# Hybrid mixer and MoE block: table loads placed by hand, conv taps spread anew, x on ACT's queue, gate columns after the first projection tile

## The chip, the cores and the metric

One core of a Trainium2 chip runs the whole block. The metric is the device time of one execution in microseconds, as the median of several runs.

## The reference, cut to what matters

The block takes x of 512 tokens by 1024 columns, in float32. Its first half, the mixer, is what the change touches:

```
h    = RMSNorm(x);  p = h @ W_in
A    : q, k, v = SiLU(causal conv of width 4)  (4 heads x 128), q and k L2-normalised per head
       beta = sigmoid(b),  g = -exp(A_log) * softplus(a + dt_bias),  cumulative sums of g per chunk of 64
       chunked gated delta rule (triangular solve per chunk, then a scan over chunks), gated RMSNorm with SiLU(z)
B    : 512 channels: GLU -> causal depthwise conv of width 31 -> LayerNorm -> swish
x    = x + concat(A, B) @ W_out
x    = x + MoE(RMSNorm(x))      top 4 of 32 experts
out  = RMSNorm(x)
```

## The kernel before, in words

The program is written engine by engine, with semaphores between them; each engine runs its list strictly in order. The stages are: setup (x is loaded in four tiles of 128 tokens, normalised, turned into the eight pieces of `hT`), the projection slots with the delta rule worked in between them, the state scan with the output projection, the routing, and 32 experts or more visits whose weights stream through a ring.

**Setup.** SP issues the first x tile, six small parameter rows, the other three x tiles (L384) and then the 1 MB units of `W_in` into a ring of eight (L393). ACT issues the conv weights, the gate columns' weights `wab` and three small vectors (L723 to L727), and then, for each x tile, runs Square, Ln and Exp (L734 to L739). DVE scales the rows (L1056), PE turns them (L1714), ACT and DVE copy the eight pieces of `hT` (L748 and L1059). PE then waits for all eight pieces and multiplies the gate columns (L1717 to L1725), and only then begins the first projection tile.

**Slots.** A slot `s` on PE projects tile `s` of 128 columns, in eight steps `c` (L1889), into one of three PSUM banks. Tiles 0 to 7 are pairs for the conformer (value, gate), tiles 8 to 19 are q, k, v of the four heads, tiles 20 to 23 are z. Between the steps of a slot PE runs the small products of the gates, the column sums of squares `ssum` and the steps of the delta rule, at places given by `AT`. The other engines walk through the same slots, one or two behind:

- ACT, in slot `s`: the exponentials of the delta rule (`gdn(h, 0)`), the copies of tile `s - 1` (`tile_copy`), its tanh (`tile_tanh`), the normalisation factor of tile `s - 2` (`tile_rs`: Ln, then Exp, of the column sums), the scaled copies of keys and values (`gdn(h, 3)`).
- DVE, in slot `s`: the conformer's value tile (`cf_value`) in every other slot up to 8, the width-4 conv of q, k, v in three steps (`conv4`, L1133), SiLU (L1154), the normalisation (`norm`, L1163), the masks and subtractions of the delta rule (`level`, `level_x`), and in between the 4 x 31 taps of the conformer's depthwise conv (`tap(n)`, L1112: one tap is one pass over 512 columns). The lists `jobs` and `steps` are laced, one job after each step. All taps must be done before slot 20.
- POOL squares q and k for the column sums (L554) and masks the decays.

Delta rule slots come in threes for each head, from slot 12 on: steps 0 to 4, 5 to 9 and 10 to 15. I call them the first, second and third slot. The last one ends on PE with the products at L1862, which wait among others for the normalisation factor of the next head's k.

**Gates.** The gate columns' result is turned by `gates(0)` in slot 0; DVE and ACT make beta and g; `gates(1)` in slot 2 sums g on PE, and DVE (L1080 to L1087) and ACT (L763 to L767) finish the sums and exponentials before either enters its slots.

## Time and profile before

| | us |
|---|---|
| median of 3 runs | 1415.91 (1415.48 to 1416.41) |
| profiled execution, its own time | 1417.43 |
| span of its trace | 1415.7 |
| PE busy | 1248.4 (88%) |
| DVE busy | 676.5 (48%) |
| ACT busy | 221.5 (16%) |
| POOL busy | 320.6 (23%) |

The span is the time from the first to the last instruction that the trace holds. A busy share is a mean over stages with different limits, so each stage has to be looked at by itself. In the timelines, a row says when a group of instructions began, how long it took, on which engine and line; the bracket at its end says how long the engine sat idle ahead of it and what released it.

### The profile page before, as it was taken

The numbers are of one execution on the slowest core, as the hardware profiler recorded it, in microseconds if no ns is written. First come the engines' busy times: TensorE is split into PE (matmuls) and PEld (weight loads), VectorE is DVE, ScalarE is ACT, GpSimd is POOL, SyncE is SP. The second block draws the span as 40 slices with busy tenths as digits, with TensorE's granted clock in tenths as the row PEclk, the third lists the DMA queues.
The fourth block names the chain that finished last, engine by engine and source line by source line (L and its number), as shares of the span: only waits on it lengthen the run. The fifth ranks groups of instructions, "written<-read, shape, count | busy, mean of one in ns | idle before, by whom it ended". The sixth has DMA issues, their size and how long they took to land.

```text
span 1415.7 us, 32879 instructions
## 1 busy us (share of the span) xinstructions
PE 1248.4 (88%) x12814; PEld 534.1 (38%) x12815; DVE 676.5 (48%) x1360; ACT 221.5 (16%) x439; POOL 320.6 (23%) x432
## 2 busy tenths in 40 slices
PE   6989999999599999899989899788977878889992
PEld 3434444465324443333433333233332332333331
DVE  2797666343643355334444333335443334353428
ACT  3104535412200001000001100000010000000113
POOL 5001101000322224222223312222233222222321
PEclk9999999999899999999999999999999999999996
DMA  9211000042489999999999999999999999999996
GB/s 302 84 60 60 31 31 1 33 176 89 162 325 404 418 416 418 419 420 420 419 420 419 418 420 420 419 420 420 420 418 419 420 420 419 421 419 419 391 412 241
DMA packets 86446, 455.34 MB, mean 322 GB/s; under 512 B 16316, under 2 KB 26612, under 8 KB 37222
## 3 DMA queue, kind: packets, MB, share of 16 engines
q1 hardware_dynamic: 71766, 434.18, 75.2%
q0 software_dynamic: 11568, 18.92, 3.6%
q10 hardware_dynamic: 3072, 1.69, 0.5%
q8 instruction: 28, 0.46, 0.1%
q14 instruction: 12, 0.10, 0.0%
HBM read 445.02 MB, written 14.81 MB: 325 GB/s over the span
## 4 chain that ended last, share of the span: by engine, by line
PE 47%; DMA 38%; DVE 9%; ACT 3%; issue 2%; SPq 0%; DVEq 0%; POOL 0%; ACTq 0%; POOLq 0%
DMA ring<-in_w_gate_up_dram 37%; PE bank L2112 23%; PE bank L2166 8%; DVE dslots L1112 4%; PE bank L1963 4%; PE bank L1779 4%; PE bank L1774 2%; DVE hbuf L1679 1%; ACT L823 1%; DVE qkbuf L1133 1%; PE bank L2098 1%; PE bank L1928 1%; PE bank L1932 1%; PE bank L1847 0%; PE bank L1911 0%
## 5 line engine op out<-in xcount | busy, mean ns | idle before, releaser
L2112 PE MATMUL bank<-ring,wq 128*32 128x512 f32 x4992 | 572.4, 608 | 89.0 <-DMA ring<-in_w_gate_up_dram 86.8
L2112 PEld LDWEIGHTS bank<-ring,wq 128*32 128x32 f32 x4992 | 160.6, 112 | 460.5 <-issue 458.4
L2166 PE MATMUL bank<-dslots,intra 128*32 128x256 f32 x5056 | 282.3, 379 | 4.3 <-DMA dslots<-in_w_down_dram 4.2
L2166 PEld LDWEIGHTS bank<-dslots,intra 128*32 128x32 f32 x5056 | 164.6, 110 | 129.6 <-issue 28.7
L1492 DVE TENSOR_REDUCE small<-bank 128x4 f32<-128x8 f32 x33 | 5.4, 165 | 434.8 <-PE bank L2076 434.8
L1000 ACT ACTIVATE zrows<-intra 128x1024 f32<-128x1024 f32 x31 | 32.8, 1058 | 825.3 <-DVE intra L1585 825.3
L1779 PE MATMUL bank<-hbuf,ring 128*128 128x512 f32 x320 | 154.4, 625 | 0.0
L616 POOL COPY idx_in<-idx 128x4 int32 (+1 forms) x32 | 11.9, 370 | 584.1 <-DVE wq L1470 562.8
L1557 DVE STREAM_TRANSPOSE wq<-bank 128x512 f32<-128x512 f32 x124 | 77.8, 684 | 72.2 <-PE bank L2112 72.2
L621 POOL DMA_INDIRECT wq<-xn_rows,idx_in x82 | 101.1, 1234 | 44.3 <-POOL idx_in L616 28.0
L626 POOL DMA_INDIRECT y_rows<-rows,idx_out x79 | 81.0, 1026 | 54.4 <-POOL idx_out L616 26.1
L1112 DVE SCALAR_TENSOR_TENSOR dslots<-dslots,small 128x512 f32<-128x512 f32 x120 | 86.3, 757 | 0.7
L1779 PEld LDWEIGHTS bank<-hbuf,ring 128*128 128x128 f32 x320 | 59.1, 195 | 63.4 <-issue 60.4
L1470 DVE STREAM_TRANSPOSE wq<-wq 128x1024 f32<-128x1024 f32 x31 | 63.4, 2046 | 10.3 <-DMA wq<-xn_rows,idx_in 10.3
L1963 PE MATMUL bank<-ring,dslots 128*128 128x512 f32 x128 | 60.7, 608 | 1.4 <-DVE dslots L1244 1.4
L994 ACT ACTIVATE rows<-bank,small 128x256 f32<-128x256 f32 x124 | 48.5, 474 | 73.9 <-PE bank L2166 73.9
L633 POOL DMA_DIRECT2D spare<-in_gdn_dt_bias_dram x93 | 51.9, 565 | 0.1
L1597 DVE SCALAR_TENSOR_TENSOR intra<-zrows,intra 128x1024 f32<-128x1024 f32 x31 | 38.0, 1225 | 17.9 <-PE bank L2166 17.3
L1578 DVE TENSOR_TENSOR zrows<-wq,small 128x256 f32<-128x256 f32 x124 | 44.1, 418 | 0.0
L1461 DVE TENSOR_SCALAR rows<-slot_no,small 128x512 bf16<-128x512 bf16 x136 | 39.1, 350 | 9.8 <-DVE place L1496 9.4
L1578 DVE TENSOR_TENSOR intra<-wq,small 128x256 f32<-128x256 f32 x124 | 43.1, 410 | 0.0
L554 POOL TENSOR_TENSOR sqbuf<-qkbuf 128x512 f32<-128x512 f32 x8 | 10.9, 1361 | 129.7 <-DVE qkbuf L1154 129.7
(294 smaller groups left out, 891.8 us busy)
## 6 DMA issues: line engine op xcount, KB each, us to landing
ring<-in_w_gate_up_dram SPq DMA_DIRECT2D x254, 1024.0 KB, 24.3
dslots<-in_w_down_dram SPq DMA_DIRECT2D x124, 1024.0 KB, 26.5
ring<-in_w_in_dram SPq DMA_DIRECT2D x12, 1024.0 KB, 11.8
ring<-in_w_out_dram SPq DMA_DIRECT2D x4, 1024.0 KB, 4.9
ring<-in_w_down_dram SPq DMA_DIRECT2D x4, 1024.0 KB, 23.7
dslots<-y_rows SPq DMA_DIRECT2D x2, 2048.0 KB, 19.9
rows<-in_x_dram SPq DMA_DIRECT2D x4, 512.0 KB, 6.1
hbuf<-in_x_dram SPq DMA_DIRECT2D x4, 512.0 KB, 5.1
```

The costliest lines, as they stand in the source:

```text
L621: pool.indirect_dma_start(out=xg[:, g, :], out_offset=None, in_=xn_q, in_offset=bass.IndirectOffsetOnAxis(ap=numbers[:, g:g + 1], axis=0), ...
L626: pool.indirect_dma_start(out=y_q, out_offset=bass.IndirectOffsetOnAxis(ap=numbers[:, g:g + 1], axis=0), in_=y[:, g, :], in_offset=None, b ...
L633: pool.dma_start(spare[0:1, k * H:(k + 1) * H], gdn_dt_bias[0:1, :]).then_inc(done, 16)
L994: ins = A(yb[:, g, :], bank[4 + g // 2][:, (g % 2) * QD:(g % 2 + 1) * QD], ACT.Copy, scale=gates[:, bass.ds(stage * GROUPS + g, 1)])
L1112: own.mark(V.scalar_tensor_tensor(out=cacc[:, j, :], in0=ubuf[:, j, k:k + SEQ], scalar=PT[:, j, k:k + 1], in1=cacc[:, j, :], op0=ALU.mult, ...
L1470: V.transpose(xT.rearrange("p g (c s) -> p g c s", c=KC), xg.rearrange("p g (r c) -> p g c r", c=KC)).then_inc(xt_ready, 1)
L1557: V.transpose(hidT[:, g, :, :].rearrange("p h (c s) -> p h c s", c=KC), bank[g][:, :].rearrange("p (h r c) -> p h c r", h=2, c=KC)).then_i ...
L1578: V.tensor_tensor(out[:, g, :].rearrange("p (b s) -> p b s", b=KC), hidT[:, g, half, :].rearrange("p (b s) -> p b s", b=KC), bias.to_broad ...
L1779: ins = M(bank_of(s)[:, :], unit_ap(u)[:, c, half * P:(half + 1) * P], hT[:, c, :], start=(c == 0), stop=(c == KC - 1))
L1963: ins = M(pair[half][:, :], lhs, w, start=(kc == 0), stop=(kc == KC - 1))
L2112: ins = M(bank[g][GROUP * j:GROUP * (j + 1), :], x[:, g, c * GROUP:(c + 1) * GROUP], w[:, :, j * QD:(j + 1) * QD], start=(c == 0), stop=(c ...
L2166: ins = M(b[GROUP * j:GROUP * (j + 1), col:col + QD], actT[:, g, c * GROUP:(c + 1) * GROUP], w[:, cc, j * QD:(j + 1) * QD], start=(c == 0 ...
```

## The change

- SP no longer issues x tiles 1 to 3; ACT does, behind the conv weights.
- PE begins tile 0 as soon as its first piece of `hT` is there, and waits piece by piece. The gate columns follow behind tile 0, `gates(0)` moves to slot 1.
- DVE's and ACT's ends of the gate sums move into slot 2, between taps.
- ACT asks for the Ln table ahead of each wait for column sums, and for the tanh table behind each Exp.
- The number of taps in each slot changes: 8 instead of 9 in slots 2 and 3, 10 instead of 11 in slots 4 to 8, 5 instead of 6 in slots 9 to 11, and 3, 6 and 8 instead of 2, 6 and 6 in the first, second and third slot of the delta rule.

```diff
             sp.dma_start(xr[:, 0, :], x2d[0:P, :]).then_inc(x_in[0], 16)
...
-            for t in range(1, T):
-                sp.dma_start(xr[:, t, :], x2d[t * P:(t + 1) * P, :]).then_inc(x_in[t], 16)
...
             act.dma_start(prow[0:TAPS, :], cf_dw_w[0]).then_inc(param_in, 16)
+            for t in range(1, T):
+                act.dma_start(xr[:, t, :], x2d[t * P:(t + 1) * P, :]).then_inc(x_in[t], 16)
             act.dma_start(wab, win[:, :, OFF_BA:OFF_BA + 2 * H]).then_inc(gate_in, 16)
...
-            act.wait_ge(gsum_done, 1)
-            act.wait_ge(gc_ready, 1)
-            own.mark(A(eg, gc, ACT.Exp))
-            own.mark(A(kts, kts, ACT.Exp))
-            A(gtB, view(bank[4], 128, 2, TH), ACT.Exp).then_inc(ab_act, 1)
+            def gate_exps():
+                act.wait_ge(gsum_done, 1)
+                act.wait_ge(gc_ready, 1)
+                own.mark(A(eg, gc, ACT.Exp))
+                own.mark(A(kts, kts, ACT.Exp))
+                A(gtB, view(bank[4], 128, 2, TH), ACT.Exp).then_inc(ab_act, 1)
...
                 n = 2 * a + b
+                act.preload_act_table_set("natural_log_exp_and_others")
                 act.wait_ge(ssum_done, n + 1)
                 v = sq[n % 2]
                 own.mark(A(v, bank[3 + b][:, :], ACT.Ln, bias=epst, scale=0.25))
                 own.settle()
                 A(v, v, ACT.Exp, scale=-0.5).then_inc(rs_ready, 1)
+                act.preload_act_table_set("exp_and_others")
...
             def conf_rstd():
 
+                act.preload_act_table_set("natural_log_exp_and_others")
                 act.wait_ge(var_done, 1)
                 own.mark(A(csum, MEAN_BANK[:, :], ACT.Ln, bias=epst, scale=1.0 / CF))
                 own.settle()
                 A(csum, csum, ACT.Exp, scale=-0.5).then_inc(crs_ready, 1)
+                act.preload_act_table_set("exp_and_others")
...
                     tile_tanh(s - 1)
+                if s == 2:
+                    gate_exps()
...
-            dve.wait_ge(gsum_done, 1)
...
-            dve.wait_ge(ab_act, 3)
-            V.tensor_tensor(ge, beta, eg, ALU.mult).then_inc(ga_ready, 1)
+            def gate_sums():
+                dve.wait_ge(gsum_done, 1)
+                own.mark(V.tensor_copy(gc, view(bank[4], 64, T, H)))
+                own.settle()
+                own.mark(V.tensor_tensor(kts, view(bank[4], 96, T, H), gc, ALU.subtract))
+                own.settle()
+                dve.sem_inc(gc_ready, 1)
+
+            def gate_key():
+                dve.wait_ge(ab_act, 3)
+                V.tensor_tensor(ge, beta, eg, ALU.mult).then_inc(ga_ready, 1)
...
                     steps = [0, 1, 2, 3]
-                    jobs = [lambda: conv4(p, 0), lambda: (conv4(p, 1), tap(1), conv4(p, 2)), lambda: silu(p),
-                            lambda: (norm(s - 2), tap(1))]
+                    jobs = [lambda: conv4(p, 0), lambda: (conv4(p, 1), tap(1), conv4(p, 2)),
+                            lambda: (tap(1), silu(p)), lambda: (norm(s - 2), tap(1))]
+                elif 5 in steps:
+                    jobs = [lambda: (tap(1), conv4(p, 0)), lambda: (tap(1), conv4(p, 1)),
+                            lambda: (conv4(p, 2), tap(1)), lambda: (silu(p), tap(1)),
+                            lambda: (tap(1), norm(s - 2), tap(1))]
                 elif steps:
                     jobs = [lambda: (tap(1), conv4(p, 0)), lambda: (tap(1), conv4(p, 1)),
-                            lambda: (conv4(p, 2), tap(1)), lambda: (silu(p), tap(1)),
-                            lambda: (norm(s - 2), tap(1)), lambda: tap(1)]
+                            lambda: (tap(1), conv4(p, 2), tap(1)), lambda: (silu(p), tap(1)),
+                            lambda: (tap(1), norm(s - 2), tap(1)), lambda: tap(1)]
                 elif s > Q0:
-                    jobs = [lambda: tap(2), lambda: conv4(p, 0), lambda: tap(1), lambda: conv4(p, 1),
+                    jobs = [lambda: tap(1), lambda: conv4(p, 0), lambda: tap(1), lambda: conv4(p, 1),
                             lambda: tap(1), lambda: conv4(p, 2), lambda: tap(1), lambda: silu(p),
-                            lambda: norm(s - 2), lambda: tap(1)]
-                elif s >= 2:
-                    jobs = [lambda: tap(9 if s < 4 else 11)]
+                            lambda: tap(1), lambda: norm(s - 2)]
+                elif s == 2:
+                    jobs = [lambda: tap(2), gate_sums, lambda: tap(2), gate_key, lambda: tap(4)]
+                elif s == 3:
+                    jobs = [lambda: tap(8)]
+                elif s >= 4:
+                    jobs = [lambda: tap(10)]
...
-            pe.wait_ge(h_act, KC // 2)
-            pe.wait_ge(h_dve, KC // 2)
-            pe.wait_ge(gate_in, 48)
...
+            def gate_columns():
+                pe.wait_ge(gate_in, 48)
...
                 for c in range(KC):
+                    if s == 0 and c % 2 == 0:
+                        pe.wait_ge(h_act, c // 2 + 1)
+                    elif s == 0:
+                        pe.wait_ge(h_dve, c // 2 + 1)
                     proj(s, c)
-                    if s == 0 and c == 1:
+                    if s == 0 and c == KC - 1:
+                        gate_columns()
+                    if s == 1 and c == 2:
                         gates(0)
```

Three places show how the instructions move. The line numbers of the changed kernel differ from those of the kernel before, so the same work carries another number.

PE, from the last turning of x to the second projection tile. L1714 turns x, L1723 are the gate columns, L1779 the projection, L1738 is `gates(0)`. Before:

```order
L1714 MATMUL bank7<-consts,rows 128x128
L1723 MATMUL bank3<-hbuf,small 8x512 [waits gate_in,h_dve,h_act]
L1723 MATMUL bank3<-hbuf,small 8x512 x7
L1779 MATMUL bank0<-hbuf,ring 128x512 [waits slot_in0] x2
L1738 MATMUL bank4<-small,convbuf 128x8 [waits fold_ready,ab_copied]
L1738 MATMUL bank4<-small,convbuf 128x8 x3
L1779 MATMUL bank0<-hbuf,ring 128x512 [waits slot_in0] x6
L1779 MATMUL bank1<-hbuf,ring 128x512 [waits slot_in1] x8
```

The same place in the changed kernel, where L1794 is the projection, L1737 the gate columns and L1753 `gates(0)`:

```order
L1794 MATMUL bank0<-hbuf,ring 128x512 [waits slot_in0,h_act]
L1794 MATMUL bank0<-hbuf,ring 128x512 [waits slot_in0,h_dve]
L1737 MATMUL bank3<-hbuf,small 8x512 [waits gate_in]
L1737 MATMUL bank3<-hbuf,small 8x512 x7
L1794 MATMUL bank1<-hbuf,ring 128x512 [waits slot_in1] x3
L1753 MATMUL bank4<-small,convbuf 128x8 [waits fold_ready,ab_copied]
L1753 MATMUL bank4<-small,convbuf 128x8 x3
L1794 MATMUL bank1<-hbuf,ring 128x512 [waits slot_in1] x5
```

The gate columns went behind the eight matmuls of tile 0 (two of them are shown), each of which now has its own wait for a piece of `hT`.

ACT, slot 10: the copies and tanh of k's tile and the normalisation factor of q's. L813 is tanh, L823 Ln, L825 Exp, L785 and L792 the next tile's copies. Before:

```order
L813 ACTIVATE convbuf<-qkbuf 128x512 [waits silu_ready,conv_ready]
L823 ACT_TABLE_LOAD
L823 ACTIVATE sqbuf<-bank3,consts 128x512 [waits ssum_done]
L825 ACT_TABLE_LOAD
L825 ACTIVATE sqbuf<-sqbuf 128x512 [waits act_self]
L785 ACTIVATE convbuf<-bank1 128x512 [waits conv_ready,proj_done]
L792 ACTIVATE vbuf<-bank1,small 128x512
```

And after, where L811 is tanh, L822 Ln, L824 Exp, L783 and L790 the copies:

```order
L811 ACTIVATE convbuf<-qkbuf 128x512 [waits silu_ready,conv_ready]
L819 ACT_TABLE_LOAD
L822 ACTIVATE sqbuf<-bank3,consts 128x512 [waits ssum_done]
L824 ACTIVATE sqbuf<-sqbuf 128x512 [waits act_self]
L825 ACT_TABLE_LOAD
L783 ACTIVATE convbuf<-bank1 128x512 [waits conv_ready,proj_done]
L790 ACTIVATE vbuf<-bank1,small 128x512
```

There are two loads in either; the second one moved from ahead of Exp to behind it.

DVE, the end of a second slot of the delta rule and the first step of the third. L1154 is SiLU, L1112 a tap, L1168 `level`, L1163 `norm`, L1173 `level_x`. Before:

```order
L1154 SCALAR_TENSOR_TENSOR qkbuf<-convbuf,qkbuf 128x512 [waits tanh_ready]
L1112 SCALAR_TENSOR_TENSOR dslots<-dslots,small 128x512 [waits dve_self]
L1168 TENSOR_TENSOR dslots<-bank5,dslots 128x256 [waits p_done]
L1163 SCALAR_TENSOR_TENSOR qkbuf<-qkbuf,sqbuf 128x512 [waits rs_ready]
L1112 SCALAR_TENSOR_TENSOR dslots<-dslots,small 128x512 [waits dve_self] x2
L1173 TENSOR_TENSOR dslots<-dslots,bank7 128x256 [waits xx_done]
```

And after, with L1161, L1119, L1175, L1170 and L1180 in their places:

```order
L1161 SCALAR_TENSOR_TENSOR qkbuf<-convbuf,qkbuf 128x512 [waits tanh_ready]
L1119 SCALAR_TENSOR_TENSOR dslots<-dslots,small 128x512 [waits dve_self]
L1175 TENSOR_TENSOR dslots<-bank5,dslots 128x256 [waits p_done]
L1119 SCALAR_TENSOR_TENSOR dslots<-dslots,small 128x512 [waits dve_self]
L1170 SCALAR_TENSOR_TENSOR qkbuf<-qkbuf,sqbuf 128x512 [waits rs_ready]
L1119 SCALAR_TENSOR_TENSOR dslots<-dslots,small 128x512 [waits dve_self]
L1180 TENSOR_TENSOR dslots<-dslots,bank7 128x256 [waits xx_done]
```

One of the two taps that followed the norm now stands ahead of it.

## Rows read from the trace of the kernel before

**Rows 1.** Table of stages: length, busy us (instructions) by engine, PEclk, DMA share, GB/s.

```profile
22.50:98.80 76.30, 76.30 (x204) 35.28 (x200) 57.17 (x96) 9.82 (x18) 0.00 (x0) 1.00 0.40 126
...
560.00:1320.00 760.00, 668.08 (x8048) 259.10 (x8044) 310.16 (x625) 61.99 (x120) 201.60 (x246) 0.98 1.02 419
```

**Rows 2.** Timeline of setup on SP and ACT; the last two: unit 0 of W_in.

```profile
1.91 2.47 ACTq L725 DMA_DIRECT2D small<-in_gdn_dt_bias_dram  x1
3.45 1.30 SPq L384 DMA_DIRECT2D rows<-in_x_dram  x3
7.05 1.06 ACT L734 ACTIVATE zrows<-rows 128x1024 f32<-128x1024 f32 x1 [4.90 <-issue]
9.09 1.06 ACT L734 ACTIVATE zrows<-rows 128x1024 f32<-128x1024 f32 x1 [0.33 <-DMA rows<-in_x_dram]
16.19 2.42 ACT L748 ACTIVATE hbuf<-bank,small 128x512 f32<-128x512 f32 x4 [2.19 <-PE bank L1714]
...
L393 SPq DMA_DIRECT2D ring<-in_w_in_dram x1: 434/434/434, 4.8 to 4.8; - x1
...
DMA to landing us min/median/max: 10.6/10.6/10.6
```

**Rows 3.** Timeline of PE: the gate columns and the first projection tile.

```profile
18.96 3.60 PE L1723 MATMUL bank<-hbuf,small 128*8 128x512 f32 x16 [2.21 <-ACT hbuf L748]
22.49 1.98 PE L1779 MATMUL bank<-hbuf,ring 128*128 128x512 f32 x4
```

**Rows 4.** Table of stages, during the gate columns; columns as in rows 1.

```profile
19.00:22.00 3.00, 3.00 (x16) 0.45 (x16) 0.00 (x0) 0.00 (x0) 2.00 (x11) 0.50 1.16 289
```

**Rows 5.** Timeline of PE: projections and sums up to the first delta slot.

```profile
57.78 41.08 PE L1779 MATMUL bank<-hbuf,ring 128*128 128x512 f32 x95
103.17 2.08 PE L1796 MATMUL bank<-sqbuf,consts 128*128 128x512 f32 x2 [4.31 <-POOL sqbuf L554]
105.04 8.38 PE L1779 MATMUL bank<-hbuf,ring 128*128 128x512 f32 x16
...
123.70 0.69 PE L1818 MATMUL bank<-qkbuf 128*64 128x64 f32 x16 [2.51 <-DVE qkbuf L1163]
124.31 3.31 PE L1779 MATMUL bank<-hbuf,ring 128*128 128x512 f32 x4
```

**Rows 6.** Timeline of DVE: twenty taps, and the norm of the first q.

```profile
59.10 13.33 DVE L1112 SCALAR_TENSOR_TENSOR dslots<-dslots,small 128x512 f32<-128x512 f32 x20
...
112.32 0.69 DVE L1163 SCALAR_TENSOR_TENSOR qkbuf<-qkbuf,sqbuf 128x512 f32<-128x512 f32 x1 [3.25 <-ACT sqbuf L825]
```

**Rows 7.** Timeline of ACT: loads and Ln in a second delta slot, third's end.

```profile
182.45 1.28 ACT L823 ACT_TABLE_LOAD   x1
183.75 0.69 ACT L823 ACTIVATE sqbuf<-bank,consts 128x512 f32<-128x512 f32 x1
184.45 1.28 ACT L825 ACT_TABLE_LOAD   x1
...
203.20 0.60 ACT L848 ACTIVATE rows<-bank 128x512 f32<-128x512 f32 x1 [2.32 <-PE bank L1865]
```

**Rows 8.** Timeline of DVE: the norm in the same second slot.

```profile
186.41 0.69 DVE L1163 SCALAR_TENSOR_TENSOR qkbuf<-qkbuf,sqbuf 128x512 f32<-128x512 f32 x1 [1.17 <-ACT sqbuf L825]
```

**Rows 9.** Timeline of PE: third slots of the second and the third head.

```profile
188.93 0.68 PE L1847 MATMUL bank<-dslots 64*64 64x64 f32 x16 [1.81 <-DVE dslots L1173]
189.54 3.68 PE L1779 MATMUL bank<-hbuf,ring 128*128 128x512 f32 x4
...
201.02 1.09 PE L1862 MATMUL bank<-rows,dslots 64*64 64x128 f32 x16 [1.08 <-ACT sqbuf L825]
...
240.44 1.09 PE L1862 MATMUL bank<-rows,dslots 64*64 64x128 f32 x16 [1.08 <-ACT sqbuf L825]
```

**Rows 10.** DMA queues from 24 to 25 us: packets, MB, share; q10 ACT, q1 SP.

```profile
q10 hardware_dynamic: 78, 0.30, 77.8%
q1 hardware_dynamic: 83, 0.08, 24.1%
```

More of the change, by code:

```diff
@@ L1079, in _ @@
                                    op0=ALU.mult, op1=ALU.mult).then_inc(g_ready, 1)
-            dve.wait_ge(gsum_done, 1)
-            own.mark(V.tensor_copy(gc, view(bank[4], 64, T, H)))
-            own.settle()
-            own.mark(V.tensor_tensor(kts, view(bank[4], 96, T, H), gc, ALU.subtract))
-            own.settle()
-            dve.sem_inc(gc_ready, 1)
-            dve.wait_ge(ab_act, 3)
-            V.tensor_tensor(ge, beta, eg, ALU.mult).then_inc(ga_ready, 1)
+            def gate_sums():
[8 more added lines that the diff above has]
+                V.tensor_tensor(ge, beta, eg, ALU.mult).then_inc(ga_ready, 1)
             def cf_value(j):
@@ L1716, in _ @@
                         ins.then_inc(x_turned, 1)
-            pe.wait_ge(h_act, KC // 2)
-            pe.wait_ge(h_dve, KC // 2)
-            pe.wait_ge(gate_in, 48)
-            for r in range(2):
-                for j in range(4):
-                    c = 4 * r + j
-                    ins = M(bank[3][GROUP * j:GROUP * j + 2 * H, :], wab[:, c, :], hT[:, c, :], start=(r == 0),
-                            stop=(r == 1), skip_group_check=True)
-            ins.then_inc(ab_done, 1)
+            def gate_columns():
+                pe.wait_ge(gate_in, 48)
+                for r in range(2):
+                    for j in range(4):
+                        c = 4 * r + j
+                        ins = M(bank[3][GROUP * j:GROUP * j + 2 * H, :], wab[:, c, :], hT[:, c, :], start=(r == 0),
+                                stop=(r == 1), skip_group_check=True)
+                ins.then_inc(ab_done, 1)
             def bias_turn():
```

## The prediction, made before the changed kernel ran

> **What bounds the kernel now.** I read the table of stages first, then the timelines of PE, DVE and ACT up to 285 us, then the chain of waits, and last the packets of the two DMA queues. In the expert stage the DMA queues are the bound: from 560 to 1320 us their share is 1.02 at 419 GB/s, while PE is busy for 668 of the 760 us [rows 1]. The first loads of that stage are released by semaphores that PE and DVE raise at the end of the mixer. So the stage begins when the mixer ends, and a microsecond saved ahead of it moves everything behind it. The question is what the mixer's front, 0 to 285 us, loses.
>
> There the projections on PE run without a gap, at full clock, from 22.5 to 98.8 us: PE is busy 76.30 of 76.30 us [rows 1]. Behind that PE waits for others: 4.31 us for the squares of the first q tile, 2.51 us for the second norm [rows 5], and then, in the delta rule, 1.81 and 1.08 us in the three slots of the second head [rows 9], with the first head's like them. Some of these waits cost twice: after them the same matmuls take up to twice as long. After the 2.21 us wait ahead of the gate columns [rows 3] the granted clock reads 0.50, the 1.2 GHz level, from 19 to 22 us [rows 4].
>
> **Part by part: the start.** Three x loads leave SP, where they took 1.30 us to issue, and are issued by ACT ahead of its first Square. That Square starts at 7.05, because ACT was issuing until then, and the next one waits 0.33 for x [rows 2]. I take 1.30 us more issue and no wait for x: the setup chain on ACT ends 0.97 later. Bounds: 0.33 earlier (the 2.47 us that one small load's issue takes [rows 2] is a stall that absorbs the new ones), or some 4 us later (first rival). On SP the weight units are issued 1.30 earlier; unit 0 landed at 4.8 + 10.6 = 15.4 [rows 2].
>
> The first tile no longer waits for all eight pieces of h and the gate columns. Its first piece is ready one copy after 16.19, 2.42 / 4 = 0.6 us [rows 2], so at 16.8 + 0.97 = 17.8, against 22.5 now [rows 3]. A piece is two matmul rows of 41.08 / 95 = 0.43 us [rows 5], 0.86 in all, and two pieces arrive every 0.6 us, one from ACT and one from DVE, so the tile does not starve. Tile 0 takes 8 x 0.86 = 6.9 us. The gate columns move behind it and cost 16 rows. They took 3.60 us at half clock; behind dense work I take 1.8. Start: 22.5 - 17.8 - 1.8 = **2.9 us** earlier. The small gate products keep their number; the gate sums and exponentials put about 0.9 us between the first taps on DVE. That hides behind PE: DVE's second value tile needs four tiles and the gate columns and products, 17.8 + 1.8 + 4 x 6.9 + about 2, so 49, and without the products DVE would be there a little earlier. Without that cover they cost 0.9.
>
> **The stretch to the first delta slot.** DVE has ten taps fewer before the first delta slot: 73 + 18 = 91 now, 66 + 15 = 81 after. A tap takes 13.33 / 20 = 0.67 us [rows 6], which makes 6.7 us. In each of the two norm slots the norm waits 3.25 us for ACT [rows 6]. One of the two table loads in that chain goes, and one tap is put into the wait, which leaves 3.25 - 1.3 - 0.67 = 1.3. Against this, the new load behind the Exp stands ahead of the next tile's copy on ACT, and the next conv waits for that copy: 1.3 for the load and 1.2 for two copies, against 1.3 of norm and tap on DVE, make 1.2 us in one slot; in another the conv waits about 0.5 for PE's tile. PE's 76.3 us are ten and a half tiles, 72.5, and 3.8 of small products; so tile 7 ends at 17.8 + 1.8 + 8 x 6.9 + 3.8 = 78.6, and with 0.6 for its tanh DVE has its last value tile at 79.2. From there come 25 taps and 9 conv steps at 0.67, 0.6 for the value tile, 3.2 for three silus and two norms, and waits of 4.3 (1.3 + 1.3 + 1.2 + 0.5): DVE ends its second norm near 110.
>
> PE asks for that norm after 76.3 us as now, up to the square's wait, and then 121.2 - 103.2 = 18.0 us less the 2.5 that the low clock costs there (below): 17.8 + 1.8 + 76.3 + 15.5 = 111.4. So PE becomes the bound, with 1.4 us to spare on DVE. What PE gains beyond the start: the wait of 4.31; the two matmul rows behind it at 2.08 instead of about 1; sixteen rows at 8.38 instead of 16 x 0.43 = 6.9; the wait of 2.51; and four rows at 3.31 instead of 1.98 [rows 3, 5]. Together 4.31 + 1.0 + 1.5 + 2.51 + 1.3 = **10.6 us**. With the start, 13.5.
>
> **The delta slots.** Of the two table loads in the chain from tanh to norm factor, the change takes one off, not both. The load ahead of Ln comes behind the same slot's tanh, on an engine that works in order, and that tanh ends just where the load begins, at 182.45 [rows 7]. So Ln starts as late as now. The load between Ln and Exp, 1.28 us from 184.45 [rows 7], goes: the norm factor is ready 1.3 us earlier.
>
> In the second slot of three the norm on DVE waits 1.17 us now [rows 8]. After, one of the two taps that followed it stands ahead of it and fills that wait. The norm moves 0.6 up and the step behind it 1.3 up. PE's matmul that waits for that step 1.81 us then waits 0.5, and I take it that the four rows behind it run at 1.98 as four rows do at full clock [rows 3], instead of 3.68 [rows 9]: 1.3 + 1.7 = 3.0. In the third slot two taps are new. One delays v's last conv step by 0.67, and with it tanh, load, Ln and Exp; the load that went gives 1.3 back. PE's wait of 1.08 for the Exp [rows 9] shrinks to about 0.4: 0.7. So 3.7 for each three slots, twice: **7.4 us**. In the third such group DVE now has taps where it had few, which eats the gain of its second slot; its third slot has none, and the wait of 1.08 goes: **1.1 us**. In the third slots the extra load behind the Exp is followed by a wait of ACT for PE, 2.32 us now [rows 7], so I cost it at nothing; without that cover it costs 1.3 a time. The conformer's own norm loses one load, but PE is busy beside it: nothing.
>
> **Sum.** 2.9 + 10.6 + 7.4 + 1.1 = 22.0 us. The profiled execution took 1417.43 us around a span of 1415.7, so about 1395.4 of its own; the median of the runs is 1415.91, so **1394 us**.
>
> **A price that page and row state differently.** From the tanh's end to Ln, with a load between, the trace has 1.3 us: the load starts at 182.45, Ln at 183.75, and nothing is idle [rows 7]. The Trainium skill, in "ScalarE: Activation LUTs", section "What ACT_TABLE_LOAD costs", gives about 2.66 us for every switch, of which 1.38 are a drain. By it the factor would be ready 1.4 us earlier still; PE's own work then caps the gain at 0.4 in two slots, and the sum would be 22.8, so 1393. The trace shows no drain beside these loads, and I keep 1.3.
>
> **Rivals.** First, ACT's queue holds ACT back. The load issued behind the gate columns' weights took 2.47 us to issue [rows 2]. If that was a wait for the queue to drain, it now waits for x too. x and unit 0, 3 MB, are in by 15.4, so x alone is in near 10; two more slow issues follow, and the first Square starts near 12.5 instead of 8.35. That is 4 us: **1398**. What the 2.47 us waited for, no row tells, so this is the likeliest of the rivals.
>
> Second, the delta slots gain nothing, because the two new taps and the load behind the Exp fill what the removed load freed, and PE's clock still falls in the same place. For it: the fillings stand on the same two in-order engines as the chain. Against it: the waits that they go into are in the rows [rows 7, 8]. The front's 13.5 and the 1.1 remain: **1401**.
>
> Third, better than forecast: ACT's stall absorbs the new issues, and the wait of 0.4 goes too: **1391**.
>
> Fourth, no change, **1416**: the expert stage is bound by DMA anyway, and gives the time back if its loads do not start earlier. Against it: their releases come from the mixer.
>
> Fifth, slower: x starves on its own queue behind the weight units. The last Square needs x near 13; each microsecond later costs one, and from 35 on the change loses. If the eight units of 1 MB went first, x would land near 39 (3 MB took until 15.4), which gives **1420**. Against it: where both queues had work, from 24 to 25 us, they moved 78 and 83 packets, and the ACT queue's were the larger ones, 0.30 MB against 0.08 [rows 10].
>
> **How the numbers follow.** A difference under 0.2%, 2.8 us, counts as none. Forecast (1391 to 1396.5) 0.58, ACT's queue 0.17, no gain in the slots 0.12, better 0.06, no change 0.03, slower 0.04. The first four are faster: 0.93. The range reaches from 1389 to 1402: it takes in the first four with their bounds, and leaves out the last two and the tails.
>
> **What would show it.** The first Square near 8.3 and the first projection matmul near 17.8; the gate columns at full clock in about 1.8 us; no PE wait of over 1 us up to the first delta slot; one load, not two, between tanh and norm factor; a second group of three delta slots that is 3.7 us shorter; the expert stage of the same length, 22 us earlier. A first Square past 11, a half-clock stretch left in the second delta slots, or DVE ending its second norm after PE asks for it would make the forecast wrong.

## The result, and the profile after

The changed kernel takes 1405.42 us (median of 4 runs, 1405.13 to 1405.8), the kernel before 1415.70 (4 runs on the same chip, 1414.98 to 1416.41). The ratio is 0.9923 with a 95% interval of 0.9908 to 0.9937. So the change is faster, as forecast, but by 10.3 us where 22 were forecast. The profiled execution took 1405.8 us around a span of 1404.1. In spans the gain is 1415.7 - 1404.1 = 11.6 us, and that is what the rows below divide up. It is 1.3 more than in the medians, because the profiled execution of the kernel before (1417.43) lay 1.7 above its median and that of the changed kernel 0.4.

Where it came from, and where some of it went back, is read off from where the same instruction of PE starts in both traces:

| PE starts | before | after | gain so far |
|---|---|---|---|
| gate columns and the start of tile 0 both paid (below) | 22.49 | 21.80 | 0.7 |
| first delta product (L1818, now L1833) | 123.70 | 113.57 | 10.1 |
| first step of the first delta slot (L1847, now L1862) | 133.83 | 122.93 | 10.9 |
| second head's first product | 165.95 | 152.35 | 13.6 |
| third head's first product | 206.75 | 190.15 | 16.6 |
| fourth head's first product | 246.16 | 232.91 | 13.25 |
| first expert matmul | 389.91 | 377.89 | 12.0 |
| end of the span | 1415.7 | 1404.1 | 11.6 |

The first line counts 19.89 for the first projection and the 1.91 us of gate columns that now follow it. Up to the third head the gain grows; there 3.35 us are lost, and 1.6 more by the end.

**The start.** The timeline of ACT (start, length, engine and line; ACTq is ACT issuing a DMA):

```profile
1.46 1.36 ACTq L722 DMA_DIRECT2D rows<-in_x_dram  x3
2.85 0.46 ACTq L723 DMA_DIRECT2D small<-in_w_in_dram  x1
3.33 5.96 ACTq L724 DMA_DIRECT2D small<-in_gdn_dt_bias_dram  x1
...
10.74 1.06 ACT L731 ACTIVATE zrows<-rows 128x1024 f32<-128x1024 f32 x1 [8.60 <-issue]
```

The issue behind the gate columns' weights, 2.47 us in [rows 2], now takes 5.96. The first Square starts at 10.74 instead of 7.05. The idle time before it is put down to "issue": ACT had not finished issuing. PE's timeline:

```profile
19.89 7.13 PE L1794 MATMUL bank<-hbuf,ring 128*128 128x512 f32 x16 [0.70 <-ACT hbuf L745]
26.96 1.91 PE L1737 MATMUL bank<-hbuf,small 128*8 128x512 f32 x16
98.00 1.02 PE L1811 MATMUL bank<-sqbuf,consts 128*128 128x512 f32 x2
113.57 0.69 PE L1833 MATMUL bank<-qkbuf 128*64 128x64 f32 x16
122.93 0.68 PE L1862 MATMUL bank<-dslots 64*64 64x64 f32 x16 [0.77 <-DVE dslots L1225]
```

The gate columns take 1.91 us against 3.60 [rows 3]. The waits of 4.31 and 2.51 [rows 5] are gone: 98.00 and 113.57 carry no bracket. A new one, 0.77 for a DVE step, stands at 122.93. The longest entry of PE's waits from 15 to 300 us (total, times, longest):

```profile
PE bank L1862 <- DVE dslots L1180: 5.7, 4, 3.2
```

**The third head.** One wait of 3.2, in the third head's second slot (the eighth delta slot), is most of that entry, and it is longer than any there was before in the delta slots, where [rows 9] have 1.81. PE's timeline around it, and the table of stages (columns as in rows 1) for the rows behind it:

```profile
136.84 0.68 PE L1862 MATMUL bank<-dslots 64*64 64x64 f32 x16 [0.88 <-DVE dslots L1180]
174.64 0.68 PE L1862 MATMUL bank<-dslots 64*64 64x64 f32 x16 [1.12 <-DVE dslots L1180]
184.43 1.09 PE L1877 MATMUL bank<-rows,dslots 64*64 64x128 f32 x16 [0.47 <-ACT sqbuf L824]
214.53 0.68 PE L1862 MATMUL bank<-dslots 64*64 64x64 f32 x16 [3.21 <-DVE dslots L1180]
215.14 3.62 PE L1789 MATMUL bank<-ring,hbuf 128*128 128x512 f32 x4
```

```profile
214.50:218.70 4.20, 4.17 (x21) 2.04 (x22) 2.07 (x4) 0.00 (x0) 0.00 (x0) 0.60 0.01 4
```

After the wait four rows take 3.62 us, at a granted clock of 0.60 over the stretch, so mostly at the 1.2 GHz level; at full clock they take 1.98. I call such rows half-clock rows. DVE, ACT and POOL, each from its own timeline, show why the step came so late:

```profile
206.65 1.28 ACT L819 ACT_TABLE_LOAD   x1
207.95 0.69 ACT L822 ACTIVATE sqbuf<-bank,consts 128x512 f32<-128x512 f32 x1
208.67 0.63 ACT L824 ACTIVATE sqbuf<-sqbuf 128x512 f32<-128x512 f32 x1
```

```profile
209.02 0.42 DVE L1175 TENSOR_TENSOR dslots<-bank,dslots 128x256 f32<-128x256 f32 x1
209.36 1.20 DVE L1119 SCALAR_TENSOR_TENSOR dslots<-dslots,small 128x512 f32<-128x512 f32 x1
210.47 1.75 DVE L1170 SCALAR_TENSOR_TENSOR qkbuf<-qkbuf,sqbuf 128x512 f32<-128x512 f32 x1
212.15 1.75 DVE L1119 SCALAR_TENSOR_TENSOR dslots<-dslots,small 128x512 f32<-128x512 f32 x1
214.06 0.42 DVE L1180 TENSOR_TENSOR dslots<-dslots,bank 128x256 f32<-128x256 f32 x1 [0.16 <-DVE dslots L1119]
```

```profile
208.52 1.48 POOL L551 TENSOR_TENSOR sqbuf<-qkbuf 128x512 f32<-128x512 f32 x1 [7.74 <-DVE qkbuf L1161]
209.97 1.71 POOL L573 TENSOR_TENSOR dslots<-dslots 128x512 f32<-128x512 f32 x1
211.75 1.59 POOL L576 TENSOR_TENSOR dslots<-dslots 128x512 f32<-128x512 f32 x1
```

ACT did what was planned: one load ahead of Ln, none between Ln and Exp, and the factor was there at 209.3. But the tap before the norm, the norm and the tap behind it took 1.20, 1.75 and 1.75 us where such an instruction takes 0.7. Each started while POOL was working, and each ended 0.54 to 0.56 us after POOL's instruction ended: 210.56 against 210.00, 212.22 against 211.68, 213.90 against 213.34. L1175, which has one operand in PSUM, ran inside the same POOL square (L551) at its usual 0.42. POOL's last two instructions here are the sums for the conformer's mean, which the change did not touch. It only put three more taps into this slot. The trace of the kernel before already had the price of such a meeting, DVE's row and then POOL's:

```profile
135.11 1.19 DVE L1112 SCALAR_TENSOR_TENSOR dslots<-dslots,small 128x512 f32<-128x512 f32 x1
```

```profile
134.27 1.48 POOL L554 TENSOR_TENSOR sqbuf<-qkbuf 128x512 f32<-128x512 f32 x1 [6.16 <-DVE qkbuf L1154]
```

This tap too started inside the square and ended 0.55 us after it.

**The rest.** Between 560 and 1320 us nothing changed against [rows 1]:

```profile
560.00:1320.00 760.00, 669.97 (x8056) 263.23 (x8051) 311.07 (x633) 62.00 (x120) 197.04 (x240) 0.98 1.01 419
```

From the first expert matmul to the end it is 1026.2 us, before 1025.8. So the time saved ahead of that stage does arrive at the end, but for 0.4.

### The profile page after: what moved, and what is told of

The parts are those of the page before. It is cut to its first block, busy times and chain, and to the rows that moved or that the text cites. A ratio compares the mean times of both kernels' runs of the same rounds, so it can differ in the third digit from the quotient of the medians.

```text
span 1404.1 us, 32886 instructions
## 1 busy us (share of the span) xinstructions
PE 1245.5 (89%) x12814; PEld 541.4 (39%) x12815; DVE 679.3 (48%) x1360; ACT 221.9 (16%) x439; POOL 322.0 (23%) x432
## 4 chain that ended last, share of the span: by engine, by line
PE 53%; DMA 34%; DVE 7%; issue 2%; ACT 2%; ACTq 1%; POOL 0%; SPq 0%; DVEq 0%; POOLq 0%
DMA ring<-in_w_gate_up_dram 34%; PE bank L2133 25%; PE bank L2187 9%; PE bank L1794 5%; PE bank L1984 4%; DVE dslots L1119 3%; PE bank L1789 2%; DVE hbuf L1694 1%; PE bank L1862 1%; PE bank L1869 1%; PE bank L2119 1%; PE bank L1949 1%; PE bank L1953 1%; PE bank L1932 1%; PE bank L2097 0%
## 5 line engine op out<-in xcount | busy, mean ns | idle before, releaser
L2133 PEld LDWEIGHTS bank<-ring,wq 128*32 128x32 f32 x4992 | 168.8, 112 | 452.4 <-issue 448.5
L1794 PE MATMUL bank<-hbuf,ring 128*128 128x512 f32 x320 | 148.5, 604 | 0.7 <-ACT hbuf L745 0.7
L1119 DVE SCALAR_TENSOR_TENSOR dslots<-dslots,small 128x512 f32<-128x512 f32 x120 | 89.8, 780 | 0.7 <-DVE small L1088 0.2
L1794 PEld LDWEIGHTS bank<-hbuf,ring 128*128 128x128 f32 x320 | 57.3, 190 | 59.9 <-issue 56.5
L1485 DVE STREAM_TRANSPOSE wq<-wq 128x1024 f32<-128x1024 f32 x31 | 63.6, 2051 | 10.2 <-DMA wq<-xn_rows,idx_in 10.2
L551 POOL TENSOR_TENSOR sqbuf<-qkbuf 128x512 f32<-128x512 f32 x8 | 11.8, 1472 | 122.2 <-DVE qkbuf L1161 122.2
## 6 DMA issues: line engine op xcount, KB each, us to landing
ring<-in_w_in_dram SPq DMA_DIRECT2D x12, 1024.0 KB, 10.3
```

The source lines that it names most:

```text
L1119: own.mark(V.scalar_tensor_tensor(out=cacc[:, j, :], in0=ubuf[:, j, k:k + SEQ], scalar=PT[:, j, k:k + 1], in1=cacc[:, j, :], op0=ALU.mult, ...
L1485: V.transpose(xT.rearrange("p g (c s) -> p g c s", c=KC), xg.rearrange("p g (r c) -> p g c r", c=KC)).then_inc(xt_ready, 1)
L1794: ins = M(bank_of(s)[:, :], unit_ap(u)[:, c, half * P:(half + 1) * P], hT[:, c, :], start=(c == 0), stop=(c == KC - 1))
L2133: ins = M(bank[g][GROUP * j:GROUP * (j + 1), :], x[:, g, c * GROUP:(c + 1) * GROUP], w[:, :, j * QD:(j + 1) * QD], start=(c == 0), stop=(c ...
```

## Experiments

All are edits of the changed kernel. The runs of before beside them had medians of 1417.03 (first four), 1417.47 (next four) and 1416.65 us (last two), above the 1415.70 next to which the changed kernel was timed. So ratios to before are compared, and what they can't resolve is read from the traces. "Expert start" is the first expert matmul, 389.91 before and 377.89 after.

**1. x back on SP**, behind the parameter loads, and off ACT.

```diff
+            for t in range(1, T):
+                sp.dma_start(xr[:, t, :], x2d[t * P:(t + 1) * P, :]).then_inc(x_in[t], 16)
...
-            for t in range(1, T):
-                act.dma_start(xr[:, t, :], x2d[t * P:(t + 1) * P, :]).then_inc(x_in[t], 16)
```

> The changed kernel with the three x loads back on SP, behind the parameter loads; all else as changed. Theory A (the x loads hold up ACT's own issues, and with them the first Square, which came at 10.74): ACT is done with issuing near 6.3, the first Square is at 7.05 as before, the first copy of h near 16.2, the first projection matmul near 16.9 instead of 19.89, and the time about 1402.4. Rival B (x on its own queue is worth its stall, because x lands sooner): the first Square is early but the later ones wait for x, the first projection is no earlier than 19.5, and the time is 1405 or more.

Ratio 0.9899 (0.9883 to 0.9916), 1403.0 us. ACT's timeline, then PE's:

```profile
1.92 2.50 ACTq L724 DMA_DIRECT2D small<-in_gdn_dt_bias_dram  x1
7.02 1.06 ACT L731 ACTIVATE zrows<-rows 128x1024 f32<-128x1024 f32 x1 [4.87 <-issue]
```

```profile
16.87 7.13 PE L1794 MATMUL bank<-hbuf,ring 128*128 128x512 f32 x16
```

Theory A holds: 16.87 against 19.89, 3.0 us. The move of x alone cost that. The start's other part, gate columns behind tile 0 and a wait by the piece, is worth 22.49 - (16.87 + 1.90) = 3.7 us by itself. The expert start is only 1.9 earlier, at 376.0: the lead is 3.05 up to the third head (187.10 against 190.15) and 2.07 behind its wait of 3.21, which is there as before and has a longer half-clock stretch behind it. The trace is of an execution of 1404.87 us, the longest of four (the shortest took 1401.29), so it shows this gain at its smallest.

**2. wab last on ACT's queue.**

```diff
-            act.dma_start(wab, win[:, :, OFF_BA:OFF_BA + 2 * H]).then_inc(gate_in, 16)
             act.dma_start(dtb, gdn_dt_bias[0:1, :].to_broadcast([P, H])).then_inc(gate_in, 16)
...
             act.dma_start(normcol, gdn_norm_w.rearrange("o p -> p o")).then_inc(late_in, 16)
+            act.dma_start(wab, win[:, :, OFF_BA:OFF_BA + 2 * H]).then_inc(gate_in, 16)
```

> The changed kernel with x still on ACT's queue, but the gate columns' weights (wab, 1024 packets of 32 bytes) issued last there, behind the three small loads. Theory A (the issue that stands behind wab waits until its packets are through, and these stand behind x): no issue takes over 1 us, ACT is done with issuing near 5, the first Square is near 6 when x's first tile is in, later Squares wait for x at most a little, the first projection comes near 15.5 to 16.5, and the time is 1401 to 1402. Rival B (any issue behind 1.5 MB of x on a queue waits for room): one of the small issues still takes some 5 us, the first Square stays past 10, and the time is 1405.

Ratio 0.9904 (0.9887 to 0.992), 1403.31 us; expert start 377.44. ACT's timeline, then PE's:

```profile
1.46 1.32 ACTq L722 DMA_DIRECT2D rows<-in_x_dram  x3
2.82 0.57 ACTq L723 DMA_DIRECT2D small<-in_gdn_dt_bias_dram  x1
3.41 0.91 ACTq L724 DMA_DIRECT2D small<-in_gdn_a_log_dram  x1
...
4.95 0.72 ACTq L726 DMA_DIRECT2D small<-in_w_in_dram  x1
5.77 1.06 ACT L731 ACTIVATE zrows<-rows 128x1024 f32<-128x1024 f32 x1 [3.62 <-DMA rows<-in_x_dram]
```

```profile
16.27 1.09 PE L1729 MATMUL bank<-consts,rows 128*128 128x128 f32 x8 [1.01 <-DVE rows L1060]
17.75 7.13 PE L1794 MATMUL bank<-hbuf,ring 128*128 128x512 f32 x16 [0.38 <-ACT hbuf L745]
```

The same 1.5 MB of x stand ahead on the queue, and no issue takes over 0.91 us. So it is not x as such that blocks, but an issue behind wab. Rival B falls. With x ahead of it wab itself lands later, 10.8 us after its issue instead of 7.4. But ACT is not held until wab has landed: in the changed kernel the issue ends at 9.29 and wab lands at 2.85 + 10.8 = 13.7, in the kernel before at 4.39 and 1.46 + 7.4 = 8.9. Whether it waits for room on the queue or for a part of wab's packets is not shown. The start was slower than I expected, 17.75 and not 16.5, because now the last turn waits, through DVE and ACT's Squares, for x: the first Square is five us earlier than in the changed kernel, and the first projection only 2.1. Of these 2.1 the expert start keeps 0.45: the wait of 3.21 in the third head is there, with still longer half-clock rows behind it.

**3. POOL's sums elsewhere**, ahead of the mask and the square of slots Q0 + 7 and Q0 + 10.

```diff
+                if s == Q0 + 7:
+                    pool.wait_ge(norm_ready, 4)
                     pool.wait_ge(cacc_ready, 2)
                     own.mark(nc.gpsimd.tensor_tensor(csum, cacc[:, 0, :], cacc[:, 1, :], ALU.add))
+                if s == Q0 + 10:
+                    pool.wait_ge(norm_ready, 6)
                     own.settle()
                     pool.wait_ge(cacc_ready, 3)
                     nc.gpsimd.tensor_tensor(csum, csum, cacc[:, 2, :], ALU.add).then_inc(csum_ready, 1)
...
-                if s == MEAN_AT:
```

> The changed kernel with POOL's two sums for the conformer's mean moved from the end of the eighth delta slot to the fourth delta slot and the start of the seventh; the same taps. Theory A (a DVE instruction with two SBUF inputs that starts while POOL works waits for POOL's end, and this is what made the norm and the last tap 1.75 us each): norm and tap take 0.7 again, PE's wait of 3.21 in the eighth delta slot falls to about 1, the four rows behind it take 1.98 instead of 3.62, and the time is 1401.5 (between 1401 and 1403). Rival B (the three added taps of that slot are what made it late): the wait stays near 3 and the time at 1405.

Ratio 0.9896 (0.988 to 0.9913), 1402.0 us; expert start 374.18. DVE's timeline at the same norm, and PE's:

```profile
209.41 1.19 DVE L1122 SCALAR_TENSOR_TENSOR dslots<-dslots,small 128x512 f32<-128x512 f32 x1
210.53 0.68 DVE L1173 SCALAR_TENSOR_TENSOR qkbuf<-qkbuf,sqbuf 128x512 f32<-128x512 f32 x1
211.13 0.74 DVE L1122 SCALAR_TENSOR_TENSOR dslots<-dslots,small 128x512 f32<-128x512 f32 x1
```

```profile
212.50 0.68 PE L1865 MATMUL bank<-dslots 64*64 64x64 f32 x16 [1.12 <-DVE dslots L1183]
213.12 1.98 PE L1792 MATMUL bank<-ring,hbuf 128*128 128x512 f32 x4
```

Nothing on DVE was changed, and norm and tap went from 1.75 to 0.68 and 0.74. The tap that meets the square, which still stands there, stayed at 1.19. PE's wait fell from 3.21 to 1.12 and the half-clock rows went: the third head is 3.8 us shorter. Theory A holds.

**4. Three taps earlier.**

```diff
                 elif s >= 4:
-                    jobs = [lambda: tap(10)]
+                    jobs = [lambda: tap(13 if s == 5 else 10)]
```

> The changed kernel with three more taps in slot 5 (13), so that three are left in the eighth delta slot instead of six; POOL's sums stay. Theory A (POOL's sums delay DVE): the taps no longer meet them, but the norm still does and ends between 210.6 and 212.3; PE's wait of 3.21 falls to between 0 and 1.4, and the time is 1401.5 to 1404. Rival B (tap count alone): the wait falls by 3 x 0.67 = 2.0 to 1.2, with half-clock rows left or not, 1401.8 to 1403.4; it tells little against A, but shows what the taps' place is worth. If slot 5's added taps delay the first delta slot, the first pair of delta products comes later than 113.57.

Ratio 0.9881 (0.9865 to 0.9898), 1400.27 us; expert start 372.76. DVE's timeline:

```profile
208.84 0.78 DVE L1170 SCALAR_TENSOR_TENSOR qkbuf<-qkbuf,sqbuf 128x512 f32<-128x512 f32 x1 [0.26 <-ACT sqbuf L824]
209.82 0.42 DVE L1180 TENSOR_TENSOR dslots<-dslots,bank 128x256 f32<-128x256 f32 x1 [0.20 <-PE bank L1869]
...
211.33 1.32 DVE L1140 SCALAR_TENSOR_TENSOR vbuf<-convbuf,small,vbuf 128x512 f32<-128x512 f32 x1 [0.61 <-ACT vbuf L790]
```

Better than either theory: PE's wait is gone altogether, and here DVE's step waits for PE. The norm waited 0.26 for ACT's Exp, met only the last 0.24 of the square (which ended at 209.08), took 0.78, and ran ahead of the first sum; v's conv step met the second sum instead (1.32), where PE waits for nothing. POOL's square took 1.04 instead of 1.48: no tap was running when it began, as the one behind SiLU is in the changed kernel. The three taps cost nothing in slot 5, where DVE waited 2.07 us for a tile: the first delta product still came at 113.61.

**5. No preloads.**

```diff
-                act.preload_act_table_set("natural_log_exp_and_others")
...
-                act.preload_act_table_set("exp_and_others")
```

(in both places, the tiles' norm and the conformer's)

> The changed kernel without its four table preloads, so that a load stands between Ln and Exp again; all else as changed. Theory A (each norm's factor comes 1.28 later, and that is on the path in the first norms and in the third slots, while in the second slots the tap that meets POOL's square ends no earlier than the Exp anyway): the two first norms end 2.6 later, PE's first delta product waits some 2.4 us and runs some rows at half clock, the third slots' wait grows from 0.47 to 1.8, the second slots change by 0.2 only; in sum 7 to 11 us, 1412 to 1416. Rival B (the load behind the Exp delays the next copies by as much as the other one held up the Exp): no wait grows by more than 0.3, and the time stays at 1404 to 1407.

Ratio 0.9966 (0.9952 to 0.998), 1412.8 us; expert start 385.18, 7.3 later than with them. PE's timeline:

```profile
114.74 0.69 PE L1829 MATMUL bank<-qkbuf 128*64 128x64 f32 x16 [1.21 <-DVE qkbuf L1166]
...
149.26 1.09 PE L1873 MATMUL bank<-rows,dslots 64*64 64x128 f32 x16 [1.75 <-ACT sqbuf L823]
150.29 1.50 PE L1876 MATMUL bank<-dslots,kbg 64*128 64x64 f32 x16
151.72 2.07 PE L1790 MATMUL bank<-hbuf,ring 128*128 128x512 f32 x2
```

The third slots' wait grows from 0.47 to 1.75, by 1.28, one load exactly. Theory A holds; the first norm's wait was smaller than expected, 1.21 and not 2.4. In each of the first two heads the load costs more than its own length, some 3.1 us: the rows behind the longer wait run at half clock (1.50 and 2.07 above, 1.11 and 1.13 in the changed kernel). The load behind the Exp is covered.

**6. The taps of before.**

```diff
-                elif s == 3:
-                    jobs = [lambda: tap(8)]
-                elif s >= 4:
-                    jobs = [lambda: tap(10)]
+                elif s >= 3:
+                    jobs = [lambda: tap(9 if s < 4 else 11)]
```

(and the other slots' lists as before, with gate sums and gate key left between the taps)

> The changed kernel with the taps where the kernel before had them (9, 9, 11 and 6 a slot, and the order of the delta slots); preloads, x queue, gate columns as changed. Theory A (ten taps fewer ahead of the first delta slot are what lets PE run into it without a wait): the second norm on DVE ends about 6 us later, PE's first delta product waits 4 to 6 us with half-clock rows behind it; the third head gets its 4.5 us back because its second slot has three taps again; 1406 to 1409. Rival B (the preloads alone made the front faster): no wait there over 2 us, and with the third head's loss gone the time is near 1400.

Ratio 0.9899 (0.9883 to 0.9916), 1403.03 us; expert start 374.59, 3.3 earlier than the changed kernel. PE's timeline:

```profile
117.14 0.69 PE L1827 MATMUL bank<-qkbuf 128*64 128x64 f32 x16 [2.21 <-DVE qkbuf L1170]
```

Both theories missed. The front is slower, but by 117.14 - 113.57 = 3.6 us and with a wait of 2.2, not 4 to 6. The third head then gives back more than that: the fourth head's first product comes at 230.76 instead of 232.91. As the change placed them, the new tap counts cost more than they brought: 2.15 us up to there. The other 1.15 of the 3.3 come behind the slots (see below).

**7. x on SP and three taps earlier** (edits 1 and 4 together).

> The changed kernel with x back on SP and three more taps in slot 5, three fewer in the eighth delta slot. If the two losses are independent, the start's 3.0 and the third head's 5.0 add up: first projection near 16.9, the eighth delta slot without a PE wait over 0.5, 1397 to 1398.5. If DVE becomes the bound ahead of the first delta slot once PE starts earlier (its second norm ended only 0.2 us ahead of PE's product), part of the start's gain is lost there as a wait of 1 to 3 us: 1399 to 1401.

Ratio 0.9857 (0.9841 to 0.9873), 1397.23 us; first projection 16.91, expert start 369.46. PE's waits from 15 to 300 us, the two on DVE's steps:

```profile
PE bank L1862 <- DVE dslots L1180: 2.3, 3, 0.9
...
PE bank L1862 <- DVE dslots L1225: 0.5, 1, 0.5
```

The two losses add up: 3.3 us against edit 4 alone at the expert start, and no new wait ahead of the first delta slot.

**8. With wab last and the sums moved as well** (edits 1 to 4, x on SP).

> As the run before it, with the gate columns' weights issued last on ACT's queue and POOL's two sums moved to the fourth and the seventh delta slot as well. The first Square near 6, but the second waits for x, which lands near 9: the first projection near 16.3 to 16.9. The sums no longer meet the norm and v's first conv step of the ninth delta slot: 0 to 0.7. So 0 to 1.2 us under the run before it, about 1397. Rival: the earlier sums meet taps on the path of the fourth and seventh delta slots, and the time is above that run's.

Ratio 0.9863 (0.9847 to 0.988), 1398.26 us; expert start 370.13. Nothing more came of it. ACT's timeline has the reason for the start: with no long issue left, x's landing is the bound.

```profile
5.48 1.06 ACT L734 ACTIVATE zrows<-rows 128x1024 f32<-128x1024 f32 x1 [3.33 <-DMA rows<-in_x_dram]
...
9.43 1.06 ACT L734 ACTIVATE zrows<-rows 128x1024 f32<-128x1024 f32 x1 [2.24 <-DMA rows<-in_x_dram]
```

The first projection came at 17.29. And once the taps are out of the way, the sums at their old place delay nothing that PE waits for.

**9 and 10. The tap in the second slots.** It is taken from ahead of the norm and put to the end of the third slots, in the kernel of run 7 and in the changed kernel.

```diff
-                            lambda: (tap(1), norm(s - 2), tap(1))]
+                            lambda: (norm(s - 2), tap(1))]
...
-                            lambda: (tap(1), norm(s - 2), tap(1)), lambda: tap(1)]
+                            lambda: (tap(1), norm(s - 2), tap(1)), lambda: tap(2)]
```

> As the kernel with x on SP and three taps in slot 5, and in the second delta slots the tap ahead of the norm is taken away and put to the end of the third slots, where DVE waits 2.1 us for PE anyway. Theory A (that tap starts while POOL squares, takes 1.19 instead of 0.7, and so makes the norm late): the norm is some 0.6 earlier, PE's waits of 0.88 in the second slots of the first two heads fall under 0.35, and the time is 1.0 to 1.8 us lower, near 1395.5 to 1396.5. Rival B (the norm waits for POOL's square with or without that tap): the waits stay over 0.7, the time as it was.

> The changed kernel with that tap's move alone (x on ACT's queue, ten taps in slot 5). In the eighth delta slot one tap fewer stands ahead of the mean. Theory A: the waits of 0.88 and 1.12 fall under 0.5, and the wait of 3.21 in the eighth delta slot by about 1 to 1.2 (the tap of 1.20 that met POOL's square goes); 3 us or more in sum, 1401 to 1403. Rival B: the two waits stay, the wait of 3.21 falls by at most 0.7, 1404 to 1406.

Ratios 0.986 (0.9843 to 0.9876) and 0.9889 (0.9872 to 0.9905), 1396.18 and 1400.64 us. PE's timeline of the second of them, then DVE's:

```profile
136.81 0.68 PE L1862 MATMUL bank<-dslots 64*64 64x64 f32 x16 [0.28 <-DVE dslots L1180]
...
211.73 0.68 PE L1862 MATMUL bank<-dslots 64*64 64x64 f32 x16 [1.29 <-DVE dslots L1180]
```

```profile
134.57 1.19 DVE L1170 SCALAR_TENSOR_TENSOR qkbuf<-qkbuf,sqbuf 128x512 f32<-128x512 f32 x1
```

Theory A holds on the waits: 0.88 and 1.12 (0.88 and 0.88 in run 7) became 0.28 and 0.28, and the eighth slot's 3.21 became 1.29, by more than the 1 to 1.2 expected (the expert start is 373.59). In part B holds as well: now the norm itself meets the square and takes 1.19. In the first two heads one tap's length went; in the eighth slot the norm and the tap behind it now meet the square and the first sum, and no longer the two sums. Run 9's expert start is 368.62, 0.8 before run 7's; in the time the two can't be told apart. Runs 7 and 9 are the best versions found, both about 20 us under before and nearly twice the change's gain.

## Why the forecast was right in direction and wrong in size

| term | forecast | measured |
|---|---|---|
| start | 2.9 | 0.7 |
| stretch to the first delta slot | 10.6 | 10.9 - 0.7 = 10.2 |
| heads one and two | 7.4 | 16.6 - 10.9 = 5.7 |
| third head | 1.1 | 13.25 - 16.6 = -3.35 |
| behind it | 0 | 11.6 - 13.25 = -1.65 |
| sum | 22.0 | 11.6 |

**The start: the failed step is "1.30 us more issue and no wait for x".** The first rival had the mechanism right, that the long issue would wait for x too, but gave it 0.17. Its price of 4 us was too high: the first Square came at 10.74, between 8.35 and its 12.5. Runs 1 and 2 show the mechanism as the rival put it, with one correction: the issue behind wab blocks, not an issue behind x, and it is not held until the queue is empty. The other steps held: the gate columns took 1.91 (forecast 1.8), and tile 0 did not starve.

**The stretch: right in size and place, with less room.** The wait of 4.31 and that of 2.51 went, and no half-clock rows are left there. PE did become the bound, but DVE ended its second norm at 112.77 + 0.69 = 113.46, 0.1 ahead of PE and not 1.4, and the next step of the chain became a wait of 0.77. Runs 5 and 6 divide it: without the preloads the first product comes 1.2 later, with the old taps 3.6. The 6.7 us of taps brought only about half of themselves, and DVE's rows show where the rest went: with fewer taps it stands 2.07 us for a tile at 67.93 and 1.13 us for ACT's copy of v at 105.76, and in run 6 it waits at neither place.

**Heads one and two: the failed step is "one of the two taps ... stands ahead of it and fills that wait".** That tap is ready while POOL squares, and it took 1.19 to 1.20 us and not 0.67. PE's waits became 0.88 and 1.12 instead of 0.5; runs 9 and 10 moved the tap away and found 0.28. The rest of the term held: no half-clock rows, and 0.47 at the Exp (forecast 0.4). Run 5 confirms the price of a load from the row: 1.28. The 2.66 us a switch that the Trainium skill gives in "ScalarE: Activation LUTs", section "What ACT_TABLE_LOAD costs", are not seen here: the third slots' wait moved by 1.28.

**The third head: the failed step is "DVE now has taps where it had few, which eats the gain of its second slot".** I had seen the taps and priced them at nothing beyond that gain. They made a wait of 3.21 and half-clock rows behind it, 4.45 us off the forecast and the largest single miss. With POOL's sums out of the slot 2.09 of the wait went (run 3), with the tap ahead of the norm gone 1.92 (run 10), with three taps gone all of it (run 4): delays that hang on one another, and don't add. The step left POOL out, in this slot as in the second head's. Working the slot out instruction by instruction, with POOL's three instructions beside it and the price that the trace of the kernel before shows at 135.11, would have put norm and tap behind POOL. The Trainium skill has the rule that I should have weighed: in "SBUF — State Buffer", section "Terms", VectorE and GpSimd share a pair of ports, which one holds for a whole instruction while the other blocks; "GPSIMD Engine Reference", section "1. Specifications", limits this to DVE instructions in a two-port mode or with two SBUF inputs. The trace agrees with both: 1.75 against 0.7 for two SBUF inputs, and 0.42 as ever for L1175 with one input in PSUM.

**Behind it: I had costed it at nothing.** From the fourth head's last products to the expert start it is 112.32 us (265.57 to 377.89), and 111.09 before (278.82 to 389.91), with the same wait of 1.25 near its start. Behind that wait the half-clock rows last longer: the third pair of output rows starts 13.9 us into the stretch, before 13.3. At its end the 16 small products (L2012) take 1.08 instead of 0.65. The kernels of runs 5 and 6 took 111.1 and 111.2, those of the other eight runs 112.2 to 112.7. The code of that stretch is the same in all of them, so it isn't the code that decides it. With one trace of each kernel it is not shown whether the place of the stretch in time does, or what else; so the cause stays open, as does that of the 0.4 us in the expert stage.

The second rival (no gain in the delta slots) was wrong for two heads and right for the third. The fifth, x starved behind the weight units, did not come about: x landed in time, and it was ACT that came late. The third rival's 1391 is 1391.8 by its own terms (1.3 for the issues, 0.8 for two waits of 0.4). The range ended at 1402: it held each rival alone, and none of them had a slot that gets slower or a loss behind the slots. Of the signs that I had named for being wrong, one came: the half-clock stretch in a second delta slot, the third head's.

## What to carry to other kernels

A DMA issue is work on the engine that issues it: before moving loads to a queue, look for a long issue in that queue's rows, and put the load of many small packets last. Work that fills a gap on DVE must be checked against what POOL does in that very gap, since DVE instructions with two inputs in SBUF and POOL's took turns in every trace here; a gap in which DVE waits for PE is a better place than one in which it waits for ACT behind POOL. When a change redistributes work over slots, cost the slot with the most of it by its own rows, not by analogy to its sisters.

## What was not expected of the hardware

- A DMA issue on ACT behind a load of 1024 packets of 32 bytes took 2.50 us with little ahead of it, 5.96 with 1.5 MB of x ahead of it, and with that load last no issue took over 0.91.
- DVE instructions of 512 columns with two SBUF inputs that start during a POOL instruction end 0.54 to 0.56 us after it, three times in a row: 1.20, 1.75 and 1.75 us instead of 0.7. POOL's square in turn took 1.48 us when such a DVE instruction was running as it began (it ended 0.90 us after that one), and 1.04 when none was.
- After the same wait of 3.21 us, the half-clock rows that follow cost PE another 1.75 us in the changed kernel, 2.7 in run 1 and 3.1 in run 2; after the waits of 1.12 there are none.
